# Attention heads issued in pairs, in row halves and column halves of the TensorE array

**Profiler page.** The page is one execution under the profiler, slowest core; times in us unless marked ns, Lnnn a source line. Parts: engine busy times, 40 slices in busy tenths (PEclk is TensorE's granted clock), DMA queues, the critical chain, the costliest instruction groups (busy, mean ns, idle before and its releaser), DMA issues.

```text
span 680.2 us, 14161 instructions; the slowest of 8 cores (669.0 to 680.2 us)
## 1 busy us (share of the span) xinstructions
PE 565.6 (83%) x5810; PEld 500.8 (74%) x5810; DVE 430.7 (63%) x801; ACT 311.1 (46%) x614; POOL 102.4 (15%) x143
## 2 busy tenths in 40 slices
PE   6799999999998999999999999999888873233333
PEld 5699989999885999999999996898778742000001
DVE  3444888886745778886888758565533226964444
ACT  4555444477534666665666654566523412200001
POOL 0007810000000000000000001000592004233330
PEclk9899999999997999999999999989989878555555
DMA  8983468584593677776779951556554414999994
GB/s 224 302 237 109 152 196 268 170 293 132 192 307 116 219 247 246 249 246 219 239 237 295 306 164 62 195 187 217 160 171 173 187 64 136 324 339 328 344 333 180
DMA packets 35777, 149.07 MB, mean 219 GB/s; under 512 B 4096, under 2 KB 4608, under 8 KB 30464
## 3 DMA queue, kind: packets, MB, share of 16 engines
q1 hardware_dynamic: 30528, 112.89, 51.0%
q0 software_dynamic: 4608, 33.56, 14.6%
q10 hardware_dynamic: 576, 1.71, 0.8%
HBM read 148.01 MB, written 0.13 MB: 218 GB/s over the span
## 4 chain that ended last, share of the span: by engine, by line
PE 65%; DMA 16%; DVE 10%; issue 5%; ACT 3%; SPq 0%; POOL 0%; DVEq 0%; POOLq 0%; ACTq 0%
PE bank L1737 15%; PE bank L1738 15%; PE bank L1739 15%; DMA arena<-in_uv,arena 10%; DMA raw<-in_w_in 4%; PE bank L2219 4%; DMA raw<-in_w_up 2%; PE bank L2044 2%; ACT w_hi L645 1%; DVE w_lo L1045 1%; PE bank L2384 1%; PE bank L1777 1%; PE bank L2341 1%; PE bank L1787 1%; PE bank L2301 1%
## 5 line engine op out<-in xcount | busy, mean ns | idle before, releaser
L1737 PE MATMUL bank<-x_pair,w_hi 128*128 128x256 f32 x800 | 233.4, 292 | 12.3 <-ACT arena L724 5.0
L1738 PE MATMUL bank<-x_pair,w_hi 128*128 128x256 f32 x800 | 227.8, 285 | 0.0
L1739 PE MATMUL bank<-x_pair,w_lo 128*128 128x256 f32 x800 | 227.6, 285 | 0.0
L1045 DVE TENSOR_TENSOR w_lo<-raw,w_hi 128x1024 fp32r<-128x1024 f32 x122 | 151.4, 1241 | 61.4 <-ACT w_hi L645 60.9
L1737 PEld LDWEIGHTS bank<-x_pair,w_hi 128*128 128x128 f32 x800 | 154.9, 194 | 21.6 <-issue 9.2
L1738 PEld LDWEIGHTS bank<-x_pair,w_hi 128*128 128x128 f32 x800 | 154.9, 194 | 0.1
L1739 PEld LDWEIGHTS bank<-x_pair,w_lo 128*128 128x128 f32 x800 | 154.8, 194 | 0.0
L645 ACT ACTIVATE w_hi<-raw 128x1024 fp32r<-128x1024 f32 x122 | 128.4, 1053 | 22.3 <-DMA raw<-in_w_in 13.1
L2384 PE MATMUL bank<-arena 128*32 128x256 f32 x256 | 34.4, 634 | 72.9 <-DVE arena L1604 72.9
L2384 PEld LDWEIGHTS bank<-arena 128*32 128x32 f32 x256 | 6.7, 142 | 100.0 <-DVE arena L1604 99.7
L1596 DVE SCALAR_TENSOR_TENSOR arena<-arena 128x1024 f32<-128x1024 f32 x32 | 39.3, 1228 | 41.9 <-DMA arena<-in_uv,arena 41.8
(11 more groups left out here) (349 smaller groups left out, 828.1 us busy)
## 6 DMA issues: line engine op xcount, KB each, us to landing
raw<-in_w_in SPq DMA_DIRECT2D x54, 512.0 KB, 5.2
arena<-in_ada SPq DMA_DIRECT2D x48, 512.0 KB, 6.6
raw<-in_w_up SPq DMA_DIRECT2D x44, 512.0 KB, 5.8
raw<-in_w_down SPq DMA_DIRECT2D x22, 512.0 KB, 5.8
spare<-in_w_q SPq DMA_DIRECT2D x5, 1024.0 KB, 6.4
raw<-in_w_branch SPq DMA_DIRECT2D x8, 512.0 KB, 7.2
raw<-in_w_out SPq DMA_DIRECT2D x8, 512.0 KB, 5.5
spare<-in_w_out SPq DMA_DIRECT2D x8, 512.0 KB, 4.4
```

Source lines behind the costliest of these rows:

```text
L1045: dve.tensor_tensor(w_lo[:, s], raw[:, s], w_hi[:, s].bitcast(F32), ALU.subtract).then_inc(lo_ready, 1)
L1737: pe.matmul(o, w, xh, start=start, stop=False, skip_group_check=True)
L1738: pe.matmul(o, w, xl, start=False, stop=False, skip_group_check=True)
L1739: return pe.matmul(o, wl, xh, start=False, stop=stop_, skip_group_check=True)
```

**Old kernel.**

- measured, median of 3: 681.93 us
- profiled execution: 682.08 us
- its span, slowest core (cores: 669.0 to 680.2): 680.2 us
- TensorE matmul busy: 565.6 us (83%)
- VectorE busy: 430.7 us (63%)
- ScalarE busy: 311.1 us (46%)
- GpSimd busy: 102.4 us (15%)
- chain that ended last: TensorE 65%, DMA 16%, VectorE 10%

**Computes.**

```python
def first_block(x, ...):
    h = rmsnorm(x, norm_mix_g)
    proj = h @ w_in                       # 1024 x 4096
    q, k, v, u_pool, gate_logits = jnp.split(proj, [512, 1024, 1536, 2048], axis=-1)
    q = apply_partial_rotary(rmsnorm(heads(q), q_norm_g), pos)
    k = apply_partial_rotary(rmsnorm(heads(k), k_norm_g), pos)
    logit = jnp.einsum('bhqd,bhld->bhql', q, k) * 64 ** -0.5
    logit = jnp.where(k_pos <= q_pos, logit, NEG_INF)
    attn = jnp.einsum('bhql,bhld->bhqd', jax.nn.softmax(logit, axis=-1), v)
    pooled = multiscale_pool_mixer(u_pool, w_pool, pool_scale)
    gates = sigmoid(gate_logits + b_gate)
    mixed = gates[0] * (attn @ w_branch_attn) + gates[1] * (pooled @ w_branch_pool)
    x = x + mixed @ w_out
    ...                                   # a gated convolutional FFN
# second block: modulation of c by ada_w, convolution and RWKV-7 mixing, 128 experts a token out of 16384
```

**Modification.** The scores of heads 2f and 2f+1 are issued behind one tile, alternately in the upper and lower half of the array's rows; their products with the values behind another, alternately in the left and right half of its columns. A pair starts every fourth tile (14, 18, 22, 26) in place of a head every second; the turns of both heads follow three tiles later and the products with the values four tiles later. VectorE scales the rows one tile ahead of the turns. The number of instructions and their shapes stay the same.

```diff
 def score_at(h):
-    return 14 + h if h < 2 else 13 + 2 * h
+    return 14 + 4 * (h // 2)
+
+def rows_at(h):
+    return score_at(h) + 2

 def turn_at(h):
-    return 16 + 2 * h
+    return score_at(h) + 3
...
# ScalarE
-                for h in range(HEADS - 1):
+                for h in range(HEADS):
                     if j == turn_at(h):
                         turned(h)
...
                 if j == 30:
                     pool_taken(0)
-                    turned(HEADS - 1)
...
# VectorE
                 for h in range(HEADS):
-                    if j == turn_at(h):
+                    if j == rows_at(h):
                         rows(h)
...
# TensorE
-            def score(h):
-                f, p0, b = h // 2, 64 * (h % 2), h % 2
-                pe.wait_ge(S("qk_rotated"), max(f, b) + 1)
-                if h >= 2:
-                    pe.wait_ge(S("pT"), h - 1)
-                r = slice(p0, p0 + 64)
-                pe.matmul(bank[2 + b][:, 0:128], qkv[r, f, 0:128], qkv[r, 4 + f, 0:128], start=True, stop=True)
-                pe.matmul(bank[2 + b][:, 128:384], qkv[r, f, 128:256], qkv[r, 4 + f, :], start=True, stop=True)\
-                  .then_inc(S("qk_scored"), 1)
+            def score_pair(f):
+                for e in range(2):
+                    pe.wait_ge(S("qk_rotated"), max(f, e) + 1)
+                if f:
+                    pe.wait_ge(S("pT"), 2 * f)
+                for e, r in enumerate(HALF):
+                    pe.matmul(bank[2 + e][:, 0:128], qkv[r, f, 0:128], qkv[r, 4 + f, 0:128], start=True, stop=True)
+                for e, r in enumerate(HALF):
+                    pe.matmul(bank[2 + e][:, 128:384], qkv[r, f, 128:256], qkv[r, 4 + f, :], start=True, stop=True)\
+                      .then_inc(S("qk_scored"), 1)
...
-            def attend(h):
-                f, p0, b = h // 2, 64 * (h % 2), h % 2
-                pe.wait_ge(S("pT"), h + 1)
-                if h == 0:
+            def attend_pair(f):
+                pe.wait_ge(S("pT"), 2 * f + 2)
+                if f == 0:
                     pe.wait_ge(S("qk_rotated"), 4)
                     pe.wait_ge(S("v_tok"), 2)
-                o = bank[4 + f // 2][p0:p0 + 64, (f % 2) * TOK:(f % 2) * TOK + TOK]
-                v = slice(h * 64, h * 64 + 64)
-                pe.matmul(o[:, 0:128], v_tok[:, 0, v], pT[:, b, 0:128], start=True, stop=True)
-                pe.matmul(o[:, 128:256], v_tok[:, 0, v], pT[:, b, 128:256], start=True, stop=False)
-                pe.matmul(o[:, 128:256], v_tok[:, 1, v], pT[:, b, 256:384], start=False, stop=True).then_inc(S("head_out"), 1)
+                o = [bank[4 + f // 2][r, (f % 2) * TOK:(f % 2) * TOK + TOK] for r in HALF]
+                v = [slice((2 * f + e) * 64, (2 * f + e) * 64 + 64) for e in range(2)]
+                for e in range(2):
+                    pe.matmul(o[e][:, 0:128], v_tok[:, 0, v[e]], pT[:, e, 0:128], start=True, stop=True)
+                for e in range(2):
+                    pe.matmul(o[e][:, 128:256], v_tok[:, 0, v[e]], pT[:, e, 128:256], start=True, stop=False)
+                for e in range(2):
+                    pe.matmul(o[e][:, 128:256], v_tok[:, 1, v[e]], pT[:, e, 256:384], start=False, stop=True).then_inc(S("head_out"), 1)
...
                 for h in range(HEADS):
                     if j == turn_at(h):
                         turn(h)
-                    if j == turn_at(h) + 1:
-                        attend(h)
-                for h in range(HEADS):
-                    if j == score_at(h):
-                        score(h)
+                for f in range(HEADS // 2):
+                    if j == turn_at(2 * f) + 1:
+                        attend_pair(f)
+                for f in range(HEADS // 2):
+                    if j == score_at(2 * f):
+                        score_pair(f)
```

**Predicted.** TensorE was taken to set the pace where the change acts. Overlap was to save 5.2 us over four pairs, less about 1 us handed back as waiting, leaving some 4.3 us, passed to the end: 677.6 us, range 672 to 684.

**After the run.** Run time went down by 0.81%.

The changed kernel took 673.48 us (median of 5 runs), the kernel before 678.75 us beside it; the ratio is 0.9919, with a 95% interval of 0.9895 to 0.9944. That is 5.5 us of 678.75 us. The profiled execution took 674.66 us; its slowest core is core 4, with a span of 672.9 us (the cores: 656.6 to 672.9).

A forecast was written before the change was run, and what follows sets the result against it.

The forecast's parts named there:

- That opposite halves run together: Attention products, tiles 14 to 31: two successive products in opposite array halves may run together; perfect overlap saves 6.6 us.
- The size of the overlap, 1.3 us for a pair: TensorE's queue, four pairs: 1.3 us saved per pair of a possible 1.65, 5.2 us in all.
- That VectorE hands part of it back, about 1 us: Two heads' VectorE work bunched in single tiles; where VectorE is nearly full, TensorE waits, taking off about 1 us.
- That the weight ring lets VectorE lag some tiles: Tiles 14 to 31: VectorE's total is unchanged and the weight ring lets it fall some tiles behind; no separate size.
- The way to the other side: ScalarE holds evictions back for both heads' maxima; TensorE stalls 2 us per pair, 8 us against 5.2 saved: about 685 us.

**Why the prediction was right in its sum and wrong in several of its terms.**

The prediction was 677.6 us from 681.93, a gain of 4.3 us; the measured gain is 5.5 us (ratio 0.9919, 0.9895 to 0.9944; 673.48 us against 678.75 us), and 673.48 us lies inside the range of 672 to 684. That the sum came so close is luck: its terms missed by more, in opposite directions. The forecast time itself is 4.1 us too high, of which 3.2 us are its base, 681.93 us against the 678.75 us measured beside the changed kernel.

**The main cause, shown.** Two things made the kernel faster, each by about half of the measured time: the overlap of two heads' products in opposite halves of the array, and the looser schedule of the pairs. With the pairs and their schedule kept and the order on TensorE changed so that no two neighbours could run side by side (but for the first pair of scores), the stage with attention (from the first score behind tile 14 to the first filler product after the branch products) took 94.1 us on every core, against 97.4 before and a median of 92.2 in the changed kernel; in kernel time the ratios were 0.996 without and 0.9919 with the overlap. So 3.3 us of the stage are the schedule and one overlapping pair of scores (0.85 us of it), and 1.9 us the rest of the overlap. The 3.3 us are about what the parts add up to: 1.5 us of old waits that are gone, 0.8 us for four bursts fewer between the tiles (0.19 us each) and the 0.85 us.

**That opposite halves run together: right.** A pair's products with the values and scores took 1.66 us of TensorE's queue, where one head took 1.65. With both scores taken from the same rows they needed 1.51 us and not 0.85. The Trainium skill, "TensorEngine Tiling (Array Packing)", section "Key Properties", says that different tiles of the array load weights and multiply in parallel; the trace agrees, 0.85 us for two. The evidence that the prediction took for it, 896 products on 64x64 pieces at 36 ns apiece, had no product alone beside it; one head's score product of 128 columns, two instructions in 0.32 us, gives an estimate of 80 ns for an instruction of 64 columns, so it did show overlap.

**The size of the overlap, 1.3 us for a pair "because in-order issue leaves the first and the last product of each group alone": wrong.** It was the full 1.65 us, and each of the five bursts that fell away saved another 0.19 us at its borders. Even with one head's products wholly ahead of the other's, the second head's first product started at 100.08 us, before the first head's last ones (100.29 us), and the burst took 1.94 us. By this sum the queue lost 7.6 us and not 5.2.

**What the prediction did not count: the waits that the new schedule removes.** Before, TensorE waited 1.1 us for the first head's turned rows and 0.4 us for one head's scaled rows, on every core. In the changed kernel VectorE scales the rows a tile ahead of the turns, and the first heads have a tile more between their scores and their turns; both waits are gone: 1.5 us.

**That VectorE hands part of it back, about 1 us: the right mechanism, mis-sized.** TensorE's queue needed 97.4 - 7.6 - 1.5 = 88.3 us of the stage, and the median core took 92.2, so about 3.9 us came back. TensorE's waits on VectorE are some half of it: 1.9 us on core 0 (92.1 us), and 1.9 us on core 1 (90.3 us), where nothing else came back. On the slowest core they were 3.2 us. The longer wait sat elsewhere than expected: not at the heads, but behind tile 24, at a sum of the modulation whose last addition VectorE made behind two heads' masks and maxima. It was 0.5 to 2.5 us, and moving that addition ahead of the heads gave a ratio of 0.988 (0.9842 to 0.9919) and a median stage of 90.0 us. With 14 of the 16 additions of the modulation cut to a quarter of their columns three cores took 88.2 us.

**That the weight ring lets VectorE lag some tiles: wrong on most cores.** The four chunk buffers that the weights stream through ran short instead. In the changed kernel ScalarE waited 1.6 to 4.5 us for chunks between 88 and 122 us, where it had waited for none before, and VectorE idled behind it for up to 1.9 us just ahead of the two heads. Where VectorE did not idle, TensorE's wait behind tile 24 was 0.5 and 0.8 us; on the slowest core, with 1.9 us of idle VectorE, it was 2.5. So late chunks are the larger part of that wait on the slowest core and most of the difference between cores. That the chunks come late because TensorE now takes them faster is likely, but no run shows it.

**A cost that was not foreseen at all: the clock.** On seven of eight cores the granted clock fell to 0.50 for some us behind tile 24; before, it was 1.00 throughout the stage. On the slowest core the next tile then took 5.18 us (112.89 to 118.07), against 2.96 on core 1 of the same profile, whose clock stayed up, and the sum of the modulation 2.63 us against 1.78, together 3.1 us. On core 0 the same tile took 4.45 us, 1.5 us more. Six filler products in the wait kept the clock at 1.00 on all cores and the stage at 91.8 us on six of the eight. The Trainium skill, "TensorE: Matmul & The Clock Gate", section "What's actually happening", says that idle time brings the engine down to 1.2 GHz; the trace agrees in that the level is 0.50 and that work in place of the idle time keeps it up, though some idle stretches of 0.8 to 1.9 us left it at 1.00.

**The way to the other side**, ScalarE held up by the maxima of both heads and 2 us of stalls in each pair, did not come. ScalarE did wait for the maxima, 2.3 us at the longest on core 4, but TensorE's waits in the stage are all on VectorE and none is on an eviction. In the stage the gain was 7.6 us where 5.2 were forecast, the old waits 1.5 where none were counted, and the loss 3.9 where 1 was; the three misses cancelled to within 1.2 us of kernel time.

What stays open: why core 1, with a wait of 0.8 us, kept its clock while core 7, with 0.5 us, lost it; what the stage would take with no late chunk; and some 0.4 us of the stage on cores 0 and 4, which the waits and the clock leave unexplained.

**What to carry to other kernels.**

When a change shortens the busiest engine, look for the places where it waits on the next busiest one in the program's order, and at what that engine now does ahead of the awaited step: here one addition behind two heads' work, late chunks in front of them and the clock that fell behind the wait took back 2.7 us on one core and 5.6 us on the slowest, of the 6.6 us of overlap. Before trusting a gain to a mechanism, run the schedule without it; here half of the gain was the schedule. A wait of 1 or 2 us on TensorE can cost as much again in the tile that follows, by its clock, so work placed in it may cost nothing: the filler took 2.6 us of TensorE and the stage was no longer for it at the median (91.8 against 92.2 us), though the kernel's time did not show a gain.

**What the runs showed of the hardware that was not expected.**

- The starts of products in opposite halves of the array do not stay in program order: with an even head's three products (two instructions each) issued ahead of the odd head's, the odd head's first started 0.21 us before the even head's third.
- A pair's burst took what one head's took, 1.66 against 1.65 us, so the second head's products cost TensorE's queue 0.01 us, weight loads included.
- The granted clock fell to 0.50 behind waits of 0.5 to 2.5 us, on some cores and not on others: a wait of 0.8 us left it at 1.00 on one core where 0.5 us on another did not, and with the addition moved ahead, waits of 1.7 and 1.9 us behind tile 29 left it on two cores. With each head's products together it fell on core 3 (0.72 on average from 106 to 112 us) with no wait listed in that window and the 16 one-column instructions of the sum in it, so a listed wait is not the only way to it.
- Adding work to TensorE left the stage no longer: with both scores of a pair taken from the same rows, 2.6 us more of scores, the stage was 91.2 us on most cores against a median of 92.2 us in the changed kernel, and the granted clock stayed at 1.00 on every core.
